# Dealing the rows of a weight block out over the sixteen shares of a transfer

**Profiler page.** One profiled execution on the slowest core, in us unless ns is written; L12 is line 12 of the kernel. 1 busy time (PEld: TensorE's weight loads), 2 busy tenths in 40 slices (PEclk: granted clock), 3 DMA queues, 4 the chain that ended last, 5 costly groups with the idle time before them and its releaser, 6 DMA issues.

```text
span 1128.4 us, 12534 instructions; the slowest of 8 cores (1120.2 to 1128.4 us)
## 1 busy us (share of the span) xinstructions
PE 892.4 (79%) x5014; PEld 435.5 (39%) x5014; DVE 190.3 (17%) x391; ACT 184.4 (16%) x365; POOL 128.9 (11%) x339
## 2 busy tenths in 40 slices
PE   4458898999999998989997777667666666666765
PEld 0017676565666655555642222222222212221222
DVE  0002332222232312223222103000000000000003
ACT  0002332323222222222221001100000000000002
POOL 3110231102101000000103000210011101110110
PEclk9868998999999999999999999998999999999999
DMA  8999999999999999999999999999999999999995
GB/s 265 335 336 342 332 334 315 311 331 340 334 339 339 338 336 345 338 340 338 339 339 335 341 340 333 341 336 335 340 344 336 343 340 339 339 341 335 318 336 211
DMA packets 55985, 373.85 MB, mean 331 GB/s; under 512 B 6738, under 2 KB 8446, under 8 KB 12792
## 3 DMA queue, kind: packets, MB, share of 16 engines
q1 hardware_dynamic: 54408, 369.95, 96.9%
q0 software_dynamic: 1088, 2.89, 0.9%
q10 hardware_dynamic: 432, 0.22, 0.1%
HBM read 371.19 MB, written 1.84 MB: 331 GB/s over the span
## 4 chain that ended last, share of the span: by engine, by line
DMA 79%; PE 18%; issue 1%; DVE 1%; ACT 0%; SPq 0%; DVEq 0%; ACTq 0%
DMA raw<-in_w 79%; PE bank L1395 17%; PE bank L1554 1%; PE bank L1401 0%; DVE r L1127 0%; DVE w_lo L1127 0%; ACT w_hi L935 0%; ACT row_buf L935 0%; SPq L700 0%; PE bank L1646 0%; SPq L697 0%; ACT probs L1081 0%; DVE va L1127 0%; DVE rstd L1127 0%; DVE mu_sq L1127 0%
## 5 line engine op out<-in xcount | busy, mean ns | idle before, releaser
L1395 PE MATMUL bank<-raw,rows 128*64 128x512 f32 x1152 | 281.7, 610 | 84.0 <-DMA raw<-in_w 83.7
L1395 PE MATMUL bank<-u_lo,w_hi 128*128 128x266 f32 x512 | 155.1, 303 | 21.0 <-DVE w_lo L1127 15.9
L1395 PEld LDWEIGHTS bank<-raw,rows 128*64 128x64 f32 x1152 | 72.3, 137 | 242.4 <-DMA raw<-in_w 111.5
L1395 PE MATMUL bank<-raw,c_silu_of 128*32 128x512 f32 x768 | 129.6, 691 | 41.9 <-DMA raw<-in_w 37.4
L1395 PE MATMUL bank<-u_hi,w_hi 128*128 128x266 f32 x512 | 149.7, 292 | 0.0
L1395 PE MATMUL bank<-u_hi,w_lo 128*128 128x266 f32 x512 | 149.5, 292 | 0.0
L935 ACT ACTIVATE row_buf<-bank 128x512 f32<-128x512 f32 (+1 forms) x77 | 45.2, 589 | 485.6 <-PE bank L1395 485.6
L1395 PEld LDWEIGHTS bank<-u_lo,w_hi 128*128 128x128 f32 x512 | 100.3, 196 | 61.7 <-issue 56.3
L1395 PE MATMUL bank<-raw,hidden 128*64 128x512 f32 x352 | 88.3, 623 | 43.9 <-DMA raw<-in_w 43.7
L1127 DVE TENSOR_TENSOR w_lo<-raw,w_hi 128x1024 fp32r<-128x1024 f32 x64 | 79.0, 1241 | 172.5 <-ACT w_hi L935 172.5
L1183 DVE TENSOR_REDUCE added<-bank 128x168 f32<-128x336 f32 x41 | 20.7, 505 | 484.6 <-PE bank L1554 484.5
(11 more groups left out here) (269 smaller groups left out, 521.4 us busy)
## 6 DMA issues: line engine op xcount, KB each, us to landing
raw<-in_w SPq DMA_DIRECT2D x336, 1024.0 KB, 12.3
raw<-in_w SPq DMA_DIRECT2D x24, 512.0 KB, 11.2
x<-in_x SPq DMA_DIRECT2D x1, 2128.0 KB, 22.2
consts<-in_consts SPq DMA_DIRECT2D x1, 656.0 KB, 11.9
state<-in_state POOLq DMA_DIRECT2D x1, 512.0 KB, 12.4
out_ret_prompt<-state_p SPq DMA_DIRECT2D x1, 512.0 KB, 8.8
out_ret_sample<-state SPq DMA_DIRECT2D x1, 512.0 KB, 9.0
out_kv_new<-kv_own SPq DMA_DIRECT2D x1, 336.0 KB, 5.7
```

The lines of the kernel that those rows point to most:

```text
L1395: return nc.tensor.matmul(out, lhsT, rhs, start=start, stop=stop, skip_group_check=True)
```

**Starting point.**

- time, median of 3 runs: 1130.82 us (1129.38 to 1131.75)
- the profiled execution: 1130.18 us
- its span, slowest core (spans of the eight): 1128.4 us (1120.2 to 1128.4)
- moved by DMA, mean rate: 373.85 MB, 331 GB/s
- share of the weight queue's packets, of 16 engines' span: 96.9%
- PE busy: 892.4 us (79%)
- DVE, ACT, POOL busy: 190.3, 184.4, 128.9 us

**Task.**

```python
mod = silu(cond) @ w_ada + b_ada                 # 2048 x 12288
u = x * (1 + sc1) + sh1
proj = u @ w_in                                  # q,k,v (FoX), forget, q,k,v,g (retention), gA, gB
oa = forgetting_attention(qa, ka, va, logf, past)
ob = group_norm(retention(rope(qr), rope(kr), vr)) * silu(gr)
merged = sigmoid(ga) * (oa @ w_pa) + sigmoid(gb) * (ob @ w_pb)
x = LN(ALPHA * x + g1 * (merged @ w_o))
a, bv = split(u2 @ w_up)
x = LN(ALPHA * x + g2 * ((gelu(causal_dwconv3(a)) * bv) @ w_down))
```

**Patch.** The host stores the rows of most units in another order, and the transfer's source pattern undoes it, so that partition p holds the same values as before. Memory row 16 s + e now holds what goes to partition 8 e + s (e from 0 to 15, s from 0 to 7): partitions 8 e to 8 e + 7 read memory rows e, 16 + e, 32 + e, ... where they read 8 rows in a line before. The units of o and down stay as they were, and so do those that are read by halves.

```diff
+SHARE_OF = 16
 KMAJOR = ("o", "down")
@@ layout(unit)
     kind, index, first = unit
+    row, col = np.arange(P)[None, :, None], np.arange(CW)[None, None, :]
+    of_row = P // SHARE_OF * (row % SHARE_OF) + row // SHARE_OF
+    if kind in KMAJOR:
+        return (kind, index, first, 1)
     if kind not in TILES or not isinstance(index, tuple):
-        return (kind, index, first, 1)
-    row, col = np.arange(P)[None, :, None], np.arange(CW)[None, None, :]
+        return (kind, (index, first, of_row, col), 0, 1)
     of = 0 * row + col // CH if first else row // HALF + 0 * col
     head, c = (np.array([half[n] for half in index])[of] for n in range(2))
-    at = row if first else 2 * (row % HALF) + col // CH
+    at = of_row if first else 2 * (row % HALF) + col // CH
     return (kind, (head, 0, at, CH * c + col % CH), 0, 1)
@@ load(m), SyncE
                     if row is None:
-                        sp.dma_start(raw[SLOT[m]][:], a["w"][unit, :, :]).then_inc(landed[SLOT[m]], 16)
+                        whole = a["w"][unit, :, :]
+                        if UNIT_KEYS[unit][0] not in KMAJOR:
+                            whole = whole.rearrange("(s e) c -> e s c", e=SHARE_OF)
+                        sp.dma_start(raw[SLOT[m]][:], whole).then_inc(landed[SLOT[m]], 16)
```

**Predicted.** The prediction took the kernel to be bound by its weight stream; 0.6% off 276 loads of 3.08 us gave 5 us, about 4 of it counting, hence 1,127 us, range 1,106 to 1,139.

**Outcome.** Change in run time: +38.0%.

| | before | after |
|---|---|---|
| median of 10 runs each | 1132.15 us (1129.38 to 1171.90) | 1565.30 us (1549.10 to 1572.38) |
| ratio, 95% interval | | 1.3798 (1.374 to 1.3857) |
| profiled execution | 1130.18 us | 1570.73 us |
| spans of the eight cores | 1120.2 to 1128.4 us | 1475.5 to 1568.9 us |

The account below looks back on a forecast made before the run.

Parts of the forecast that it names:

- the change moves only memory addresses: For the 276 changed loads: only memory addresses move; bytes, 8 KB rows, partitions and waits stay the same.
- The sum: Weight stream: 0.6% off 276 loads of 3.08 us is 5 us, of which about 4 us count, giving 1,127 us.
- The strongest way to the other side: Engines reading neighbouring rows queue in memory: 2% on 276 loads, 17 us, 1,148 us; slower by over 0.2% had 0.23.
- That memory, not the engines, set 339 GB/s before: From 1090 to 1110 us, cores 2 and 3 drew 318 and 359 GB/s, seemingly sharing one memory limit.
- The gain from neighbours read together: In 276 changed loads, reads walking 128 KB together save an estimated 0.6% of 3.08 us each, 5 us.
- TensorE's full stretch from 100 to 300 us: TensorE is busy 187 of 200 us, so a faster stream there becomes buffer waits; about 4 of 5 us left.
- The chances and the range: Whole kernel: faster by over 0.2% 0.42, within 0.2% 0.35, slower by over 0.2% 0.23; range 1,106 to 1,139 us.

**Why the prediction was wrong.**

**The main cause.** I forecast 1,127 us, and the kernel took 1,565. The source of each changed load went from 128 rows to 16 groups of 8 rows. With that outermost count of 16 most 8 KB packets take nearly twice as long (median 569 ns for 309), and the weight stream falls from 339 to about 228 GB/s in a kernel that is bound by it. Shown by runs: the same 16 groups with rows in order took 1,565.29 us; the dealt rows in 32 groups of 4 took 1,125.95 us; three levels with 128 partitions outermost took 1,145.03 us. So the shape of the transfer is the cause, and not the order of the rows or the third level. That the shape acts by another grouping of the partitions on the DMA engines is inferred.

**The step that failed** was "the change moves only memory addresses: same bytes, same 8 KB rows, same partitions, same waits". Each item of that list is true, the packet count too. What was missing from it is how the shape of the pattern shares the rows out to the DMA engines, and at what rate they then run. The sum had no term for that; it came to 433 us (1,565.30 less 1,132.15). I read the new source pattern for where it points and not for how it is cut into shares, though the diff says in so many words that it is cut in sixteen. The list was taken as complete, and the sum that followed could only be a few microseconds either way.

**That two engines get in each other's way at a port of the on-chip memory** is the reading that fits all of it: the nearly twofold packet time, the rise to 1,566.82 us with plain transfers of 64 partitions and the rows in order (1,165.18 with as many transfers of 128 partitions), and the 397 GB/s of the unchanged loads in the changed kernel's own run. If every engine always had to share a port with another, an estimate from the undisturbed packet (8,192 bytes in 309 ns, 26.5 GB/s) gives 8 times 26.5, 212 GB/s; measured are 212 from 930 to 940 us, where every packet is a slow one, and 222 to 234 over windows of 200 us. But no trace tells the engine or the port of a packet: what is shown is that the shape of the transfer is the cause; the engines' grouping and the port are argued.

**The strongest way to the other side** was put as neighbouring reads that queue behind each other in memory, at 2%. The side was right, the mechanism not: with the rows in order and the pattern kept the kernel was no faster (1,565.29 us).

**That memory, not the engines, set 339 GB/s before** was read from one core at 318 while its neighbour drew 359, 677 together. That row is weaker than I took it for: in the same 20 us two other neighbours, cores 6 and 7, drew 348 and 343, more than the 338 to 340 that I gave for all others. Still, it holds as far as the runs can tell: after the change the unchanged loads reached 397 GB/s on core 2 while its neighbour core 3 drew 245, 642 together and so below the 677. But it was a fact of the plain transfers, and it was carried over to a transfer of another shape, which has a lower limit of its own.

**The gain from neighbours read together** was put at 0.6% a load, 5 us, of which 4 would count. With the rows dealt over 32 groups, where the loss is absent, the kernel gained 0.22% (0.12 to 0.31), 2.5 us. The sign was right; the term was sized at 4 us and measured 2.5, if the order of the rows is what made it, which no run separates from the pattern. TensorE's full stretch from 100 to 300 us, which was to swallow a fifth, can't be told from these runs.

**The chances and the range** followed from that list: 0.42 for faster, 1,139 at the top. A change of a transfer's outermost count deserved a rival of its own.

**What to carry to other kernels.**

A transfer's access pattern can change its rate by a third at the same bytes, packets and partitions (339 to 228 GB/s here), and a busy share of 1.00 does not tell the good pattern from the bad: look at GB/s and at the time of one packet. When a pattern into 128 partitions must be regrouped, keep the outermost count at 128 if possible; here 32 was as good and 16 cost 38%, and so did cutting the transfer into two of 64 partitions. Before a change of address order is judged, run the new pattern with the old order.

**What was not expected of the hardware.**

- An 8 KB packet took 309 ns in the median in the kernel with plain transfers and 569 ns in the one with 16 groups, with the engines' busy share at about 1.00 in both.
- Unchanged loads gained while the others lost: 397 GB/s on one core from 960 to 980 us, where core 1 before held 329 to 340 in every window of 60 us or more from 30 to 1,110 us.
- A source written as 16 or 32 groups raised the issue from 328 to 536 ns, and this cost nothing: the kernel with 32 groups had 535 ns and the lowest time of all.
- TensorE's granted clock fell with the stream: 0.84 of its 2.4 GHz on the slowest core after, 0.966 before, a mean over stretches at its two levels, 2.4 and 1.2 GHz. From 500 to 700 us it was 0.84 with TensorE busy 151 of 200 us, where it had been 0.99 with 171. It cost next to nothing, as TensorE holds 2% of the chain.
